# A ninth home for expert weights: the first piece of the first expert is loaded into the work area, and two tensors are moved aside on chip for it

## The chip, the cores and the metric

The kernel runs on one core of one Trainium2 chip. The metric is the device time of one execution in microseconds (us). The core has five engines that run side by side: TensorE (PE, matrix products and transposes), VectorE (DVE), ScalarE (ACT), GpSimd (POOL) and SyncE (SP), which here issues the transfers. Everything is in 32-bit floats.

## The reference, cut to what matters

Two blocks work on 512 tokens of width 1024. The first block ends with a mixture of 16 experts in which every expert picks its 64 best tokens:

```python
def ec_moe(h, router_w, w_gu, w_down):
    b, n, d = h.shape
    cap = EC_CAPACITY_FACTOR * n // N_EXPERTS                 # 64
    logits = jnp.einsum('bnd,de->bne', h, router_w, preferred_element_type=F32)
    aff = jax.nn.softmax(logits, axis=-1)
    gates, idx = lax.top_k(jnp.swapaxes(aff, 1, 2), cap)
    xs = jax.vmap(lambda hb, ib: hb[ib])(h, idx)
    def expert(args):
        xe, wgu, wd = args
        gu = jnp.einsum('bcd,df->bcf', xe, wgu)               # 1024 -> 4096
        ga, up = jnp.split(gu, 2, axis=-1)
        return jnp.einsum('bcf,fd->bcd', jax.nn.silu(ga) * up, wd)   # 2048 -> 1024
    ys = lax.map(expert, (jnp.swapaxes(xs, 0, 1), w_gu, w_down))
    ys = jnp.swapaxes(ys, 0, 1) * gates[..., None].astype(ys.dtype)
    return jax.vmap(lambda ib, yb: jnp.zeros((n, d), yb.dtype).at[ib.reshape(-1)].add(yb.reshape(-1, d)))(idx, ys)
```

Ahead of it stand a mixing block (pooling, a gated linear recurrence, attention) and a cross attention to a memory. Behind it stand a norm and the second block, in which a second sequence, the context (256 tokens), is normed, scaled and shifted, and gives keys and values beside those of the tokens. The second block ends with a product whose result is multiplied by a gate row of 1024 numbers.

## The kernel before, in words

All work is written out by hand for each engine, and semaphores order it. The on-chip memory (SBUF) holds a `ring` of eight slots of 2 MB (128 partitions of 16 KB each), `x_res` (the running sum), `hn` (the normed tokens), a `work_area` (`W`, 10304 columns of 4 bytes) and `extra` (4096 columns).

**Experts.** The 16 experts go in 8 pairs (`PAIRS`). The weights of one expert are 12 pieces of 2 MB: eight of `w_gu` and four of `w_down`, so a pair has 24 pieces and the stage 192. SP loads them in the order of use (`experts_sp`). The first eight pieces go into slots 0 to 7 as the slots come free in the stages ahead of the experts: slots 0 and 1 behind the first output product, 2 and 6 behind the queries of the cross attention, 3, 4 and 5 behind its output product (L1679), slot 7 behind the turned router logits (L1711). From then on piece n goes into slot n mod 8, and its load waits until TensorE has used the piece that lay there before (`slot_free`).

For one pair TensorE (`experts_pe`) gathers the 128 picked tokens by 32 products with one-hot matrices `sel` (L1866; they are 64 instructions in the trace), turns the gate matrix (L1873), and then does for each of the two experts eight pieces of 16 matmul records (L1883), eight transposes (L1891) and four pieces of 16 records (L1903). At the end of a pair the result is spread back by L1912 and added to `x_res` by VectorE (L1981). ScalarE drains half of the gathered tokens (L1931), does the silu (L1936) and a drain (L1938, L1942). VectorE builds the one-hot matrices (L1955, L1961), drains the other half (L1967), copies the turned gates (L1970) and multiplies silu by up (L1974).

**The context ahead of the experts.** `ctx_drain_act` writes the turned context `hcT` (128 x 2048) into W[6656:8704]. `gate_row` lies in W[9264:10288] since the modulation was computed. In the routing stage TensorE multiplies `hcT` by the weights `vb_w`, which lie in `extra` (`values_ctx_pe`, 32 records at L548), and ScalarE copies the result to the first 1024 columns of `extra` (`values_ctx_act`, L426). From there until the keys of the context behind the last pair (`keys_ctx_pe`) `hcT` is only kept; `gate_row` is kept until the last product of the kernel. The columns 1024 to 4095 of `extra` are free in that time. The buffers of the expert stage end at column 6656 of W.

**Behind the experts.** SP goes on with `second_loads`: the weights `lora` (two loads, slot 0), `kb` (slot 1), the gain row `g_row` of the final norm of the first block (slot 6, L3095) and `za` (slot 5). GpSimd, which does nothing in the whole expert stage, then multiplies the first three token tiles by that row (`two_norms_pool`, L2127).

## Time and profile before

| | us |
|---|---|
| three runs, lowest, median, highest | 1829.95, 1831.91, 1832.49 |
| the profiled execution, its own time | 1834.35 |
| the profiled execution, its span | 1831.9 |
| span: TensorE busy | 1686.4 (92%) |
| span: VectorE, ScalarE, GpSimd busy | 588.9, 468.8, 248.7 |
| granted clock of TensorE, mean | 0.988 of full |
| moved by DMA | 484.19 MB, mean 264 GB/s |

The profiled execution took 2.45 us more than its span, and 2.44 us more than the median of the three runs. A line of the profile names an engine, the line of the kernel, the operation, what it wrote and read, how often, and the time. "PE" is a matmul, "PEld" the load of its weights, "SPq" the queue of SyncE with the transfers it issues. The chain of waits follows the work back from the last instruction and says at each step who released it.

### The profile page before, as it was taken

The numbers are of one execution on the slowest core, as the hardware profiler recorded it, in microseconds if no ns is written. First come the engines' busy times: TensorE is split into PE (matmuls) and PEld (weight loads), VectorE is DVE, ScalarE is ACT, GpSimd is POOL, SyncE is SP. The second block draws the span as 40 slices with busy tenths as digits, with TensorE's granted clock in tenths as the row PEclk, the third lists the DMA queues.
The fourth block names the chain that finished last, engine by engine and source line by source line (L and its number), as shares of the span: only waits on it lengthen the run. The fifth ranks groups of instructions, "written<-read, shape, count | busy, mean of one in ns | idle before, by whom it ended". The sixth has DMA issues, their size and how long they took to land.

```text
span 1831.9 us, 21096 instructions
## 1 busy us (share of the span) xinstructions
PE 1686.4 (92%) x8647; PEld 983.8 (54%) x8647; DVE 588.9 (32%) x1061; ACT 468.8 (26%) x865; POOL 248.7 (14%) x116
## 2 busy tenths in 40 slices
PE   7999999989898898888989889889899999999998
PEld 5897586643332432424324243243486448878886
DVE  3986784540200201102002020020266351260074
ACT  4366725310000100001000010010254332353242
POOL 0004511000000000000000000000140574106430
PEclk9999999999999999999999999999999999999999
DMA  9334045349999999999999999999900006202121
GB/s 336 134 129 127 1 161 224 148 174 430 427 429 429 428 429 429 428 428 428 429 429 429 429 428 428 428 429 429 391 1 29 19 1 127 92 2 107 64 118 46
DMA packets 65594, 484.19 MB, mean 264 GB/s; under 512 B 10268, under 2 KB 17909, under 8 KB 39807
## 3 DMA queue, kind: packets, MB, share of 16 engines
q1 hardware_dynamic: 65535, 483.36, 65.1%
q8 instruction: 42, 0.69, 0.2%
q14 instruction: 17, 0.14, 0.0%
HBM read 480.94 MB, written 2.41 MB: 264 GB/s over the span
## 4 chain that ended last, share of the span: by engine, by line
PE 71%; DMA 19%; DVE 4%; issue 2%; ACT 1%; SPq 1%; POOL 1%; POOLq 0%; DVEq 0%; ACTq 0%
PE psum L548 20%; PE psum L1883 17%; DMA ring<-in_expert_w_down 15%; PE psum L1903 6%; PE psum L1866 4%; PE psum L1912 3%; DMA ring<-in_expert_w_gu 3%; PE psum L1546 2%; PE psum L2849 2%; PE psum L700 2%; PE psum L665 2%; PE psum L678 2%; PE psum L2540 1%; PE psum L1679 1%; SPq L3110 1%
## 5 line engine op out<-in xcount | busy, mean ns | idle before, releaser
L1883 PE MATMUL psum<-ring,work_area 128*64 128x512 f32 x2048 | 448.6, 594 | 35.5 <-DMA ring<-in_expert_w_gu 27.6
L1883 PEld LDWEIGHTS psum<-ring,work_area 128*64 128x64 f32 x2048 | 147.9, 137 | 329.6 <-issue 276.8
L1903 PE MATMUL psum<-ring,work_area 128*64 128x512 f32 x1024 | 232.9, 609 | 15.9 <-DMA ring<-in_expert_w_down 13.9
L1974 DVE TENSOR_TENSOR work_area<-psum,work_area 128x512 f32<-128x512 f32 x32 | 20.6, 686 | 593.4 <-ACT work_area L1936 593.4
L1903 PEld LDWEIGHTS psum<-ring,work_area 128*64 128x64 f32 x1024 | 74.8, 140 | 163.0 <-issue 142.8
L2127 POOL TENSOR_TENSOR hn<-x_res,ring 128x1024 f32<-128x1024 f32 x3 | 9.0, 3016 | 1015.7 <-DVE x_res L1981 1015.7
L1936 ACT ACTIVATE work_area<-psum 128x512 f32<-128x512 f32 x32 | 17.4, 594 | 485.6 <-PE psum L1883 485.6
L2039 POOL TENSOR_TENSOR block_lo<-ring,part_hi 128x1024 fp32r<-128x1024 f32 x35 | 86.2, 2471 | 141.9 <-ACT part_hi L2032 141.4
L548 PE MATMUL psum<-h_hi,part_hi 128*128 128x512 f32 x240 | 93.8, 391 | 1.0 <-DVE hn L819 1.0
L1981 DVE TENSOR_TENSOR x_res<-psum,x_res 128x512 f32<-128x512 f32 x64 | 44.3, 691 | 156.3 <-PE psum L1912 156.3
L548 PE MATMUL psum<-h_lo,part_hi 128*128 128x512 f32 x240 | 93.4, 389 | 0.0
L548 PE MATMUL psum<-h_hi,block_lo 128*128 128x512 f32 x240 | 93.4, 389 | 0.0
L1866 PE MATMUL psum<-work_area,hn 128*128 128x128 f32 x512 | 65.6, 294 | 19.0 <-DVE work_area L1955 19.0
L1942 ACT ACTIVATE work_area<-psum 64x512 f32<-64x512 f32 x32 | 18.9, 592 | 249.4 <-PE psum L1903 249.0
L1866 PEld LDWEIGHTS psum<-work_area,hn 128*128 128x128 f32 x512 | 64.1, 209 | 24.8 <-issue 24.8
L1912 PE MATMUL psum<-work_area 128*128 128x512 f32 x128 | 56.8, 597 | 11.2 <-ACT work_area L1942 11.2
L426 ACT ACTIVATE ring<-psum 128x512 f32<-128x512 f32 (+2 forms) x83 | 40.5, 495 | 74.9 <-PE psum L548 60.8
L2670 POOL TENSOR_TENSOR work_area<-work_area 128x1024 f32<-128x1024 f32 x20 | 47.8, 2389 | 81.6 <-ACT work_area L2602 81.5
L548 PEld LDWEIGHTS psum<-h_hi,part_hi 128*128 128x128 f32 x240 | 45.0, 188 | 12.6 <-issue 1.6
L428 DVE COPY ring<-psum 128x512 f32<-128x512 f32 (+1 forms) x47 | 29.6, 638 | 64.4 <-PE psum L548 51.6
L548 PEld LDWEIGHTS psum<-h_hi,block_lo 128*128 128x128 f32 x240 | 45.0, 188 | 9.4
L548 PEld LDWEIGHTS psum<-h_lo,part_hi 128*128 128x128 f32 x240 | 45.1, 188 | 9.2
(491 smaller groups left out, 2706.2 us busy)
## 6 DMA issues: line engine op xcount, KB each, us to landing
ring<-in_expert_w_gu SPq DMA_DIRECT2D x128, 2048.0 KB, 27.7
ring<-in_expert_w_down SPq DMA_DIRECT2D x64, 2048.0 KB, 22.2
ring<-in_w_in SPq DMA_DIRECT2D x12, 2048.0 KB, 8.8
extra<-in_w_mod SPq DMA_DIRECT2D x4, 1536.0 KB, 10.2
ring<-in_w_out SPq DMA_DIRECT2D x3, 2048.0 KB, 13.7
ring<-in_ca_wkv SPq DMA_DIRECT2D x2, 2048.0 KB, 13.1
hn<-in_w_mod SPq DMA_DIRECT2D x2, 1536.0 KB, 6.3
x_res<-in_x SPq DMA_DIRECT2D x2, 1024.0 KB, 14.3
```

Of the source, the lines that this page charges most:

```text
L426: return act.activation(o, i, ACT.Identity, **kw)
L548: ins = pe.matmul(o, l, r, start=(i == 0), stop=(i == len(pairs) - 1))
L665: ins = pe.matmul(at(score_at(u)), q_at(heads[c][j], qt), keys, start=True, stop=True)
L678: ins = pe.transpose(turn_at(m)[:, k * P:(k + 1) * P], weights_from(pbuf[u % np_], m % banks_each * per_turn + k), ident)
L700: ins = pe.matmul(B.at(g)[j * dv:(j + 1) * dv, lo:hi], v, turns_at(n)[:, j, k, lo:hi], start=(i == 0), stop=(i == len(pieces[0]) - 1), ski ...
L1866: ins = pe.matmul(psum[:, GATHER[k // 4], (k % 4) * P:(k % 4 + 1) * P], hn[:, t, k * P:(k + 1) * P], sel[:, t, :], start=(t == 0), stop=(t ...
L1883: ins = pe.matmul(psum[h * 64:(h + 1) * 64, c, :], xsT[:, k, e * CAP:(e + 1) * CAP], w[:, (2 * c + h) * BANK:(2 * c + h + 1) * BANK], star ...
L1903: ins = pe.matmul(psum[n * 64:(n + 1) * 64, 6, :], hidT[b][:, j, h, :], w[:, j, n * BANK:(n + 1) * BANK], start=(q == 0 and j == 0), stop= ...
L1912: pe.matmul(psum[:, bank, :], selgT[:, t * P:(t + 1) * P], ypair[:, n * BANK:(n + 1) * BANK], start=True, stop=True).then_inc(added_full, 1)
L1981: dve.tensor_tensor(o, psum[:, bank, :], o, ALU.add).then_inc(added, 1)
L2039: pool.tensor_tensor(low_part(i), block_view(b)[:, :, c:c + n], high[:].bitcast(F32), ALU.subtract).then_inc(w_split, 1)
L2670: pool_link(pool.tensor_tensor(total, before, pt_mla[i % N_PT], ALU.add))
```

## The change

The buffers of an expert pair move together: `hid` takes the place of `silu_g`, and all of them end at column 5632 of W instead of 6656. The 4096 columns from there, W[5632:9728], become `first_piece`, a home that is used once, for piece 0 of expert 0. It overlaps `hcT` and the first half of `gate_row`. So ScalarE copies both into `extra` behind its copy of the values, SP waits for these two copies and then loads the first piece, and GpSimd copies both back once TensorE has used the piece. The eight first slots take pieces 1 to 8, and from then on piece n goes into slot (n - 1) mod 8. In the first expert the pieces are used in the order 1 to 6, 0, 7. The first pair of TensorE stands ahead of its loop as code of its own, and the loop does seven pairs. The semaphore `ctx_homes` counts the load of `vb_w` (16), the two copies aside, the use of the first piece, and the two copies back.

```diff
         xsT = cut(W, 0, KD, P)
-        silu_g = cut(W, 1024, 2, BANK)
-        hid = cut(W, 2048, 2, BANK)
-        hidT = [cut(W, 3072 + b * 512, 4, 2, CAP) for b in range(2)]
-        sel = cut(W, 4096, T, P)
-        selg = cut(W, 4608, T, P)
-        selgT = W[:, 5120:5632]
-        ypair = W[:, 5632:6656]
+        silu_g = hid = cut(W, 1024, 2, BANK)
+        hidT = [cut(W, 2048 + b * 512, 4, 2, CAP) for b in range(2)]
+        sel = cut(W, 3072, T, P)
+        selg = cut(W, 3584, T, P)
+        selgT = W[:, 4096:4608]
+        ypair = W[:, 4608:5632]
+        first_piece = W[:, 5632:5632 + SLOT]
+        gate_aside, hcT_aside = extra[:, 1024:1024 + D], cut(extra, 2048, KD, CTX)
...
         def values_ctx_pe():
-            pe.wait_ge(sem("vb_w_in"), 16)
+            pe.wait_ge(sem("ctx_homes"), 16)
             for g in g_ctx:
                 B.drained(pe, g)
             for t, g in enumerate(g_vbc):
                 B.acquire(pe, g)
                 B.filled(product(g, B.at(g), [(hcT[:, k, t * P:(t + 1) * P], vb_w[:, k, :]) for k in range(KD)]), g)
+        ASIDE, FIRST_USED, HCT_BACK, GATE_BACK = 16 + 2, 16 + 3, 16 + 4, 16 + 5
         def values_ctx_act():
             B.full(act, g_vbc[-1])
             for t, g in enumerate(g_vbc):
                 B.full(act, g)
                 B.release(copy(act, vb_ctx[:, t, :], B.at(g)), g)
+            copy(act, hcT_aside, hcT).then_inc(sem("ctx_homes"), 1)
+            copy(act, gate_aside, gate_row).then_inc(sem("ctx_homes"), 1)
+        def put_back_pool():
+            pool.wait_ge(sem("ctx_homes"), FIRST_USED)
+            pool.tensor_copy(hcT, hcT_aside).then_inc(sem("ctx_homes"), 1)
+            pool.tensor_copy(gate_row, gate_aside).then_inc(sem("ctx_homes"), 1)
...
-        AHEAD = NSLOT
+        AHEAD = NSLOT + 1
...
+        def piece_slot(n, pair):
+            return (n - 1) % NSLOT, 3 * pair + (n - 1) // NSLOT + 1
         def load_piece(expert, i, s):
             sp.dma_start(piece_target(s, i), piece_source(expert, i)).then_inc(slot_loaded[s], 16)
+        def load_pieces(pair, pieces):
+            for n in pieces:
+                s, use = piece_slot(n, pair)
+                sp.wait_ge(slot_free[s], use - 1)
+                load_piece(2 * pair + n // 12, n % 12, s)
...
-                    sp.dma_start(vb_w, w2[:, C2["vb"]:C2["vb"] + BANK].rearrange("(k p) c -> p k c", p=P)).then_inc(sem("vb_w_in"), 16)
+                    sp.dma_start(vb_w, w2[:, C2["vb"]:C2["vb"] + BANK].rearrange("(k p) c -> p k c", p=P)).then_inc(sem("ctx_homes"), 16)
                 for i in slots:
-                    load_piece(0, i, i)
+                    load_piece(0, i + 1, i)
+            sp.wait_ge(sem("ctx_homes"), ASIDE)
+            sp.dma_start(first_piece, piece_source(0, 0)).then_inc(sem("ctx_in"), 16)
             with sp.Fori(0, PAIRS - 1) as p:
-                for n in range(AHEAD, PIECES + AHEAD):
-                    e, i = n // 12, n % 12
-                    sp.wait_ge(slot_free[n % NSLOT], 3 * p + n // NSLOT)
-                    load_piece(2 * p + e, i, n % NSLOT)
-            for n in range(AHEAD, PIECES):
-                e, i = n // 12, n % 12
-                sp.wait_ge(slot_free[n % NSLOT], 3 * (PAIRS - 1) + n // NSLOT)
-                load_piece(2 * (PAIRS - 1) + e, i, n % NSLOT)
+                load_pieces(p, range(AHEAD, PIECES))
+                load_pieces(p + 1, range(0, AHEAD))
+            load_pieces(PAIRS - 1, range(AHEAD, PIECES))
...
-        def piece(n, p):
-            s = n % NSLOT
-            pe.wait_ge(slot_loaded[s], 48 * p + 16 * (n // NSLOT + 1))
+        def piece(n, p, first):
+            if first and n == 0:
+                pe.wait_ge(sem("ctx_in"), 16 * 2)
+                return first_piece
+            s, use = piece_slot(n, p)
+            pe.wait_ge(slot_loaded[s], 16 * use)
             return slot(s)
+        def piece_done(ins, n, first):
+            if first and n == 0:
+                ins.then_inc(sem("ctx_homes"), 1)
+            else:
+                ins.then_inc(slot_free[(n - 1) % NSLOT], 1)
         before_experts = [B.last(b) for b in range(NBANK)]
+        def pair_pe(p, first):
...
+                order = (1, 2, 3, 4, 5, 6, 0, 7) if first and e == 0 else range(KD)
+                for k in order:
+                    w = piece(12 * e + k, p, first)
+                    for c in range(4):
+                        for h in range(2):
+                            ins = pe.matmul(psum[h * 64:(h + 1) * 64, c, :], xsT[:, k, e * CAP:(e + 1) * CAP],
+                                            w[:, (2 * c + h) * BANK:(2 * c + h + 1) * BANK],
+                                            start=(k == order[0]), stop=(k == order[-1]), skip_group_check=True)
+                    piece_done(ins, 12 * e + k, first)
...
+            pair_pe(0, True)
+            with pe.Fori(0, PAIRS - 1) as p:
+                pair_pe(p + 1, False)
...
         def gu_done(eng, p, e):
-            n = 12 * e + KD - 1
-            eng.wait_ge(slot_free[n % NSLOT], 3 * p + n // NSLOT + 1)
+            s, use = piece_slot(12 * e + KD - 1, p)
+            eng.wait_ge(slot_free[s], use)
         def y_done(eng, p, e):
-            n = 12 * e + 11
-            eng.wait_ge(slot_free[n % NSLOT], 3 * p + n // NSLOT + 1)
+            s, use = piece_slot(12 * e + 11, p)
+            eng.wait_ge(slot_free[s], use)
...
+            pe.wait_ge(sem("ctx_homes"), HCT_BACK)
             pe.wait_ge(block_loaded[HOME[BLOCK["lora"]]], loads_until(BLOCK["lora"]))
...
+            if i == 0:
+                act.wait_ge(sem("ctx_homes"), GATE_BACK)
             B.release(copy(act, kb_ctx[:, 2 * i:2 * i + 2, :], B.at(g).rearrange("p (c q) -> p c q", c=2)), g)
...
             rest_of_y(KD - 1)
+            dve.wait_ge(sem("ctx_homes"), GATE_BACK)
             for i, g in enumerate(g_out3):
...
             ca_wo_pool()
+            put_back_pool()
             two_norms_pool()
```

The body of `pair_pe` that is left out is that of the loop before, with `first` handed on to `piece` and `piece_done`.

**Order, TensorE, where the first pair begins.** Before, in the loop (a row is a line of the kernel, the instruction, what it writes and reads, its shape, the semaphores it waits for):

```order
L1859 UNCONDITIONAL_BRANCH [waits bank_free4,bank_free5,bank_free3,bank_free6,bank_free2,bank_free7,bank_free1,bank_free0]
L1859 ISA
L1863 ISA [waits sel_ready]
L1866 MATMUL psum<-work_area,hn 128x128 [waits added]
...
L1850 ISA [waits xsT_sb_dve,xsT_sb_act]
L1883 MATMUL psum<-ring,work_area 64x512 [waits slot_loaded0]
```

After, ahead of the loop (L1891, L1909 are the lines of the gather and of the `w_gu` product there; the rows with slots 1 to 4 are as these):

```order
L1891 MATMUL psum<-work_area,hn 128x128 [waits bank_free5,bank_free6,bank_free4,bank_free7,bank_free3,sel_ready,bank_free2,added,bank_free1,bank_free0]
...
L1909 MATMUL psum<-ring,work_area 64x512 [waits slot_loaded0,xsT_sb_dve,xsT_sb_act]
...
L1909 MATMUL psum<-ring,work_area 64x512 [waits slot_loaded5]
L1909 MATMUL psum<-ring,work_area 64x512 x7
L1909 MATMUL psum<-work_area 64x512 [waits ctx_in]
L1909 MATMUL psum<-work_area 64x512 x7
L1909 MATMUL psum<-ring,work_area 64x512 [waits slot_loaded6]
...
L1929 MATMUL psum<-ring,work_area 64x512 [waits slot_loaded7,hidT_sb_act]
```

The piece in the work area stands seventh, behind slot 5 and ahead of slot 6; slot 7 now holds the first piece of `w_down`.

**Order, ScalarE, between the routing stage and its loop over the pairs.** The two copies aside stand in one row each, ahead of the loop's table load:

```order
L427 ACTIVATE extra<-psum 128x512 [waits bank_full4]
L427 ACTIVATE extra<-work_area 128x2048
L427 ACTIVATE extra<-work_area 128x1024
L1961 UNCONDITIONAL_BRANCH
L1965 ACT_TABLE_LOAD
L1965 ACTIVATE work_area<-psum,small 128x128 [waits xsT_full]
```

Before, the branch followed the copy out of `psum` at once.

**Order, SyncE, the last loads of the experts and those behind them.** Before:

```order
L1820 DMA ring<-in_expert_w_down 128x4096 [waits slot_free6]
L1820 DMA ring<-in_expert_w_down 128x4096 [waits slot_free7]
L2058 DMA ring<-in_w_in 128x8x160 [waits slot_free0]
L2058 DMA ring<-in_w_in 128x8x256
L2058 DMA ring<-in_w_in 128x8x512 [waits slot_free1]
L3095 DMA ring<-in_final_norm_g 128x1024 [waits slot_free6]
```

After:

```order
L1836 DMA ring<-in_expert_w_down 128x4096 [waits slot_free5]
L1836 DMA ring<-in_expert_w_down 128x4096 [waits slot_free6]
L2092 DMA ring<-in_w_in 128x8x160 [waits slot_free0]
L2092 DMA ring<-in_w_in 128x8x256
L2092 DMA ring<-in_w_in 128x8x512 [waits slot_free1]
L3133 DMA ring<-in_final_norm_g 128x1024 [waits slot_free6]
```

The very last piece now lies in slot 6 instead of slot 7. So the load of the gain row, which goes into slot 6, waits for the use of the last piece where it waited for that of the last but one.

## Rows read from the trace of the kernel before

**Rows 1.** The page, 40 slices of the span: DMA busy tenths and GB/s.

```profile
DMA  9334045349999999999999999999900006202121
GB/s 336 134 129 127 1 161 224 148 174 430 427 429 429 428 429 429 428 428 428 429 429 429 429 428 428 428 429 429 391 1 29 19 1 127 92 2 107 64 118 46
```

**Rows 2.** Stretches: us, busy of PE, PEld, DVE, ACT, POOL, clock, DMA share, GB/s.

```profile
377.00:403.50 26.50, 23.09 (x116) 13.89 (x116) 16.17 (x45) 4.79 (x8) 0.00 (x0) 1.00 0.05 22
403.50:1308.00 904.50, 805.12 (x3756) 318.41 (x3752) 106.47 (x265) 70.64 (x120) 0.00 (x0) 0.98 1.01 427
```

**Rows 3.** Timeline of SP: start, length, line, operation, count.

```profile
356.85 13.92 SPq L1820 DMA_DIRECT2D ring<-in_expert_w_gu  x4
403.55 10.62 SPq L1820 DMA_DIRECT2D ring<-in_expert_w_down  x4
```

**Rows 4.** Timeline of the engines where the first pair begins.

```profile
388.07 1.08 ACT L426 ACTIVATE extra<-psum 128x512 f32<-128x512 f32 x2 [16.84 <-PE psum L548]
389.17 1.28 ACT L1931 ACT_TABLE_LOAD   x1
394.76 1.14 ACT L1931 ACTIVATE work_area<-psum,small 128x128 f32<-128x128 f32 x4 [4.31 <-PE psum L1866]
398.34 1.13 DVE L1967 TENSOR_SCALAR work_area<-psum,small 128x128 f32<-128x128 f32 x4 [5.59 <-PE psum L1866]
```

**Rows 5.** Chain of waits, first two pairs: start, length, what.

```profile
399.70 27.71 PE psum L1883 x128
430.32 13.95 PE psum L1903 x64
508.90 27.71 PE psum L1883 x128
567.99 35.30 DMA ring<-in_expert_w_down
```

**Rows 6.** Timeline, end of the first pair: its last piece.

```profile
485.57 3.65 PE L1903 MATMUL psum<-ring,work_area 128*64 128x512 f32 x16 [0.45 <-DMA ring<-in_expert_w_down]
```

**Rows 7.** Timeline: ScalarE and VectorE operations that bound those of the change.

```profile
428.06 1.29 DVE L1974 TENSOR_TENSOR work_area<-psum,work_area 128x512 f32<-128x512 f32 x2 [28.00 <-ACT work_area L1936]
1330.77 2.96 ACT L2032 ACTIVATE lora_hi<-ring 128x3328 fp32r<-128x3328 f32 x1
1316.00 1.06 ACT L2114 ACTIVATE ring<-x_res 128x1024 f32<-128x1024 f32 x1 [1.34 <-DVE x_res L1981]
1320.42 0.69 DVE L1981 TENSOR_TENSOR x_res<-psum,x_res 128x512 f32<-128x512 f32 x1 [0.17 <-PE psum L1912]
```

**Rows 8.** Groups of GpSimd by form: busy, mean ns of one.

```profile
L2812 POOL TENSOR_TENSOR oa_lo<-ring,oa_hi 128x2048 fp32r<-128x2048 f32 x1 | 4.6, 4609 | 0.0
L3145 POOL MEMSET ring<- 128x2064 f32 x1 | 1.8, 1836 | 0.0
```

**Rows 9.** Chain of waits, end of the experts.

```profile
1273.80 34.38 DMA ring<-in_expert_w_down
1308.23 3.68 PE psum L1903 x16
1319.47 8.97 POOL hn L2127 x3
```

**Rows 10.** Timeline of SP behind the experts, and one issue (KB, us to landing).

```profile
1277.53 30.36 SPq L2058 DMA_DIRECT2D ring<-in_w_in  x3
1307.93 2.15 SPq L3095 DMA_DIRECT2D ring<-in_final_norm_g  x1
ring<-in_final_norm_g SPq DMA_DIRECT2D x1, 512.0 KB, 11.5
```

**Rows 11.** Stretches with the gather of two pairs, and behind the experts.

```profile
970.20:977.70 7.50, 7.45 (x66) 7.46 (x67) 1.89 (x9) 2.43 (x5) 0.00 (x0) 1.00 0.99 422
1087.60:1096.80 9.20, 9.10 (x67) 9.10 (x68) 1.95 (x10) 2.43 (x5) 0.00 (x0) 0.81 1.00 427
1332.00:1832.00 500.00, 483.48 (x2624) 365.74 (x2624) 202.42 (x337) 194.60 (x332) 173.64 (x67) 0.99 0.18 55
```

More of the change, by code:

```diff
@@ new lines, in piece_done @@
+        def piece_done(ins, n, first):
[3 more added lines that the diff above has]
+                ins.then_inc(slot_free[(n - 1) % NSLOT], 1)
+        before_experts = [B.last(b) for b in range(NBANK)]
+        def pair_pe(p, first):
+            pe.wait_ge(sel_ready, 2 * p + 1)
+            pe.wait_ge(added, 2 * T * p + 1)
+            for k in range(KD):
+                for t in range(T):
+                    ins = pe.matmul(psum[:, GATHER[k // 4], (k % 4) * P:(k % 4 + 1) * P], hn[:, t, k * P:(k + 1) * P],
+                                    sel[:, t, :], start=(t == 0), stop=(t == T - 1))
+                if k % 4 == 3:
+                    ins.then_inc(xsT_full, 1)
+            pe.wait_ge(sel_ready, 2 * p + 2)
+            for t in range(T):
+                ins = pe.transpose(psum[:, 7, t * P:(t + 1) * P], selg[:, t, :], ident)
+            ins.then_inc(selgT_full, 1)
+            pe.wait_ge(xsT_sb[0], p + 1)
+            pe.wait_ge(xsT_sb[1], p + 1)
+            for e in range(2):
+                order = (1, 2, 3, 4, 5, 6, 0, 7) if first and e == 0 else range(KD)
[7 more added lines that the diff above has]
+                    piece_done(ins, 12 * e + k, first)
+                for b in range(2):
+                    pe.wait_ge(hid_ready, 4 * p + 2 * e + b + 1)
+                    for j in range(4):
+                        ins = pe.transpose(psum[:, TURN[b], j * P:(j + 1) * P], hid[:, b, j::4], ident)
+                    ins.then_inc(hidT_full, 1)
+                for q in range(4):
+                    b, h = q // 2, q % 2
+                    if h == 0:
+                        pe.wait_ge(hidT_sb[b], 2 * p + e + 1)
+                    if q == 0 and e == 1:
+                        pe.wait_ge(y_sb, 4 * p + 2)
+                    w = piece(12 * e + KD + q, p, first).rearrange("p (j d) -> p j d", j=4)
+                    for j in range(4):
+                        for n in range(2):
+                            ins = pe.matmul(psum[n * 64:(n + 1) * 64, 6, :], hidT[b][:, j, h, :],
+                                            w[:, j, n * BANK:(n + 1) * BANK], start=(q == 0 and j == 0),
+                                            stop=(q == 3 and j == 3), skip_group_check=True)
+                    piece_done(ins, 12 * e + KD + q, first)
+            pe.wait_ge(selgT_sb, p + 1)
+            pe.wait_ge(y_sb, 4 * p + 4)
+            for i, bank in enumerate(ADD_BANKS):
+                t, n = i // 2, i % 2
+                pe.matmul(psum[:, bank, :], selgT[:, t * P:(t + 1) * P], ypair[:, n * BANK:(n + 1) * BANK],
+                          start=True, stop=True).then_inc(added_full, 1)
```

48 lines of the change are left out of this document (removed).

## The prediction

> **What bounds the kernel now.** I read the slices of the page first. From slice 10 to slice 29 the DMA line stands at 9 and the kernel reads 428 to 430 GB/s; before and behind it moves much less [rows 1]. So the expert stage is a stretch with a limit of its own. The table of stretches gives its size: from 403.5 to 1308 us, 904.5 us, the transfer engines are busy throughout (share 1.01), at a mean of 427 GB/s, while TensorE is busy for 805 us of it [rows 2]. The stream of expert pieces sets the time there, not TensorE. Next I looked for where the stream starts. SyncE issues the last of the first eight loads by 370.77 us (356.85 + 13.92) and the next one only at 403.55 [rows 3]; in between, from 377 to 403.5, the transfer engines have a share of 0.05 [rows 2]. That gap is what the change fills. It ends when TensorE has used piece 0: it starts at 399.70 and the eight pieces take 27.71, so one takes 3.46 and slot 0 is free at 403.16 [rows 5]. Last I followed the chain of waits at the other end: it runs through the last `w_down` transfer (1273.80 + 34.38 = 1308.18), TensorE's use of it (3.68) and, from 1319.47, three GpSimd products of 8.97 in all [rows 9]. Behind that, up to 1832, everything works on chip or on loads issued relative to it, and TensorE is busy for 483 of 500 us [rows 11].
>
> **The change part by part.**
>
> *One transfer less behind 403.5 us.* Before, 192 - 8 = 184 pieces follow the restart; now 183. A piece is 128 x 4096 x 4 bytes = 2.097 MB, at 429 GB/s [rows 1] that is 4.89 us. Cross-check: (1308.18 - 403.55) / 184 = 4.92, start of the queue included. I take -4.9.
>
> The Trainium skill ("SBUF — State Buffer", in the section on a bandwidth-pool intuition that's wrong) gives about 358 GB/s between HBM and a core and calls HBM almost always the bottleneck end to end. By it a piece would be worth an estimated 5.9 us. The trace disagrees: 427 GB/s held over 904.5 us [rows 2].
>
> *Does the restart stay where it is?* The first slot is now freed by piece 1, used first: again one piece behind 399.70, so 403.16. The first piece itself is used seventh. VectorE's half of the gathered tokens and ScalarE's half are both waited for at the start, before and after, so the new order costs nothing.
>
> *Two copies aside, ScalarE.* They begin where the copy of the values ends, 388.07 + 1.08 = 389.15 [rows 4]. ScalarE takes 1.06 for 1024 columns and 2.96 for 3328 [rows 7], by the slope between them 1.90 for 2048; with 1.06 for the gate row it is done at 392.1, the table load (1.28) at 393.4, and the gathered tokens come at 394.76 [rows 4]. Cost nothing. Upper bound: 2.96 for the large copy, end at 394.45, still nothing. Beyond that lies a second cover: ScalarE's drain ends at 395.90, VectorE's at 399.47 [rows 4], 3.6 us later, and TensorE waits for both. Only a delay of over 1.3 + 3.6 = 4.9 us would move the restart, one for one.
>
> *The first piece's load.* Issued at 392.1 into an idle queue, 4.9 of transfer, so landed near 397 plus what an issue costs; 6 us are left before the next load starts at 403.55, and TensorE wants the piece only at 399.70 + 6 x 3.46 = 420.5. SyncE's wait for the copies has nothing behind it that could go before 403.16.
>
> *Slots that are freed later relative to the stream.* The stream now wants slot 6 at 403.55 + 6 x 4.89 = 432.9 (free with the eighth use, 427.4) and slot 7 at 437.8. Slot 7 holds the first `w_down` piece, used from 430.32 for 13.95 / 4 = 3.5, so free at 433.8 [rows 5]. Slack 4.0 us; before it was 8.9 there. No hole in the stream, but this is the tightest place.
>
> *Where the gain shows.* Not in the first pair: TensorE waits only 0.45 us for that pair's last piece [rows 6], so there it is nearly the bound itself. It needs 485.12 - 399.70 = 85.4 us from the first piece to the last. In the second pair it starts at 508.90 - 0.45 and would be ready for the last piece at 593.9; that piece lands at 567.99 + 35.30 = 603.29 before [rows 5] and at 598.4 now. From there on TensorE waits for the stream again and the whole 4.9 is in it.
>
> *Two copies back, GpSimd.* From about 423.9 (seven uses). A copy of 2048 columns lies between a fill of 2064 (1.84) and a product of 2048 (4.61) [rows 8]; one of 1024 costs at most 2.99 (8.97 / 3) [rows 9]. I take 4.6 + 3.0 = 7.6 for both, near the row that also reads; GpSimd is idle in the whole stage [rows 2]. They end by 431.5 and are needed behind 1308. What they could disturb is VectorE's product at 428.06. The row for that: a VectorE sum of the same kind, one input from PSUM and one from SBUF, takes 0.69 at 1320.42 while GpSimd works (1319.47 to 1328.44) [rows 7, 9], and the products at 428.06 take 1.29 for two, 0.65 each. So 0. Bound above: if all 7.6 were added to the chain to slot 7, 7.6 - 4.0 = 3.6 would be lost.
>
> The Trainium skill ("SBUF — State Buffer", reading the diagram) has VectorE and GpSimd share one port pair as an exclusive lock, where the later one waits for the whole instruction. If VectorE's copy out of PSUM at the same place were such a case, by that rule up to one copy back (4.6) would be added, 0.6 would be lost, and the sum would be -4.3.
>
> *The tail.* The gain row's load now waits for the use of the last piece: 1303.3 + 3.7 = 1307.0. Before, SyncE was held by the three loads ahead until 1307.89 and issued it at 1307.93 [rows 10], so it is hardly earlier in absolute time. It landed 11.5 us later, at 1319.43 [rows 10], and GpSimd started at 1319.47 [rows 9]: this landing, not the VectorE sum, released it. But those 11.5 us are queue. Behind the last piece lie 128 x 8 x (160 + 256 + 512) x 4 bytes = 3.80 MB and then the row's 0.52 MB, together 4.33 MB in 1319.43 - 1308.18 = 11.25 us, 385 GB/s. Now the three loads keep the queue busy until 1303.3 + 9.9 = 1313.2; the row, issued from 1307.0 to 1309.2 (2.15 as before), is in the queue 4 us ahead of that and lands at 1314.5. So the tail moves by 4.9 as well. The waits added for the copies back are met 880 us before. The gain of a loop turn fewer on TensorE lies beside the stream: 0.
>
> Sum: 1834.35 - 4.9 = 1829.45 for an execution like the profiled one. That one was 2.44 above the median, so the median goes from 1831.91 to 1827.0.
>
> **The rivals.**
>
> 1. *The gain row lands late.* If its landing keeps 11.5 us from its issue, it lands at 1318.5 and GpSimd starts 0.9 us earlier instead of 4.9: 1831.0. For it: its wait moved by one piece. Against it: the bytes ahead of it account for the time.
>
> 2. *The copies back open a hole in the stream at slot 7.* 3.6 of the 4.9 lost: 1830.6. For it: the slack is only 4.0. Against it: the 0.69 beside GpSimd.
>
> 3. *The change doesn't do what it says*: the stream is slowed elsewhere, and an early piece only makes the queue wait for a slot. 1831.9. Against it: a share of 1.01 for 904.5 us, and TensorE's waits in every later pair.
>
> 4. *Slower, by TensorE's clock.* In the gather of one pair the granted clock is 0.81 over 9.20 us where it is 1.00 in another, part of it at 1.2 instead of 2.4 GHz, and 9.10 us are needed instead of 7.45: 1.65 more [rows 11]. In the expert stage that is hidden by the stream; behind it, it isn't. Over the 500 us behind 1332 the clock is 0.99 [rows 11], some 5 us lost, or three such stretches. If the shifted work met three more, the gain would be gone; from there it turns slower, and with six more it is 1831.9 - 4.9 + 9.9 = 1836.9. For it: such stretches come without an edit that causes them. Against it: the work behind 1308 keeps its pattern.
>
> **How the numbers follow.** Forecast 0.74; rivals 1 to 4: 0.08, 0.06, 0.05, 0.07. A measurement of this kernel can tell about 0.2% (3.7 us) from no change. The forecast's own range is one clock stretch and some spread of the runs to both sides, 1825.0 to 1829.0; of its 0.74, 0.04 may measure above 1828.2. Faster: 0.70. Within 0.2%: the rest of the forecast and nearly all of rivals 1 to 3, 0.22. Slower: 0.08. The range reaches from 1824.6 to 1831.6, so that rivals 1 and 2 are in it.
>
> **What would show it.** In the profile after: ScalarE's two copies between 389 and 393; one `w_gu` load into the work area issued near 392; the next load still near 403.5; the DMA share at 1.0 from there on; the last `w_down` landing near 1303.3; GpSimd's products from about 1314.6. Wrong would be: TensorE's first piece later than 400, a dip of the share in the slice around 435, a last piece later than 1304, or the products later than 1315. If all of them hold and the time still doesn't fall, the work behind 1332 took more than its 500 us, and its clock says why.

## The result and the profile after

The changed kernel took 1826.6 us, median of 9 runs (1823.18 to 1828.11), against 1831.91 for the kernel before. The ratio is 0.9970, with a 95% interval from 0.9962 to 0.9979, so 5.5 us less (3.8 to 7.0). The forecast was 1827.0. The profiled execution has a span of 1826.0 us and 1828.11 as its own time; it was 1831.9 and 1834.35 before.

The page of the changed kernel, DMA busy tenths and GB/s in 40 slices, to be held against [rows 1]:

```profile
DMA  9434055359999999999999999999901004203121
GB/s 337 135 130 128 1 162 223 149 204 430 429 427 427 429 427 429 430 427 430 428 428 430 427 430 427 428 430 427 394 1 36 11 3 125 93 3 108 64 116 46
```

The plateau is as high as before. New is the slice ahead of it: 204 GB/s where 174 stood. That is the early piece. In what follows the restart is the first load behind the gap, the one that waits for TensorE to free the first slot. Two stretches of the same kernel (busy time of PE, PEld, DVE, ACT, POOL, then the granted clock, the DMA share and GB/s) answer to [rows 2]:

```profile
377.00:403.50 26.50, 23.08 (x112) 15.10 (x112) 15.16 (x44) 7.54 (x10) 0.00 (x0) 0.94 0.22 83
403.50:1303.00 899.50, 803.70 (x3758) 317.14 (x3754) 106.39 (x265) 70.64 (x120) 2.88 (x2) 0.99 1.00 427
```

In the gap the share rises from 0.05 to 0.22, and behind it the rate is the same 427 GB/s. The bounds of these stretches are chosen; the measured length of the stream, from the restart to the last landing, is 900.28 us (404.11 to 1304.39) instead of 904.63 (403.55 to 1308.18). The timeline of the changed kernel where the first pair begins (start, length, engine, line, operation, count, idle time and releaser), to be held against [rows 3, 4]:

```profile
387.97 2.86 ACT L427 ACTIVATE extra<-work_area 128x2048 f32<-128x2048 f32 x2
389.97 9.01 PE L1891 MATMUL psum<-work_area,hn 128*128 128x128 f32 x64 [2.51 <-DVE work_area L1989]
390.84 1.28 ACT L1965 ACT_TABLE_LOAD   x1
390.85 0.33 SPq L1857 DMA_DIRECT2D work_area<-in_expert_w_gu  x1
395.45 1.14 ACT L1965 ACTIVATE work_area<-psum,small 128x128 f32<-128x128 f32 x4 [3.32 <-PE psum L1891]
399.02 1.12 DVE L2001 TENSOR_SCALAR work_area<-psum,small 128x128 f32<-128x128 f32 x4 [7.31 <-PE psum L1891]
400.25 5.33 PE L1909 MATMUL psum<-ring,work_area 128*64 128x512 f32 x23 [0.83 <-issue]
404.11 0.35 SPq L1836 DMA_DIRECT2D ring<-in_expert_w_down  x1
```

The two copies aside take 2.86 us, and ScalarE then still waits 3.32 for the gathered tokens. The restart is at 404.11, 0.56 later than before, although the gather began 0.92 earlier: here the gather took 9.01 us, with a mean granted clock of 0.81 over it. In the kernel before it took 7.4, in a stretch at full clock:

```profile
390.80:398.40 7.60, 7.51 (x67) 7.51 (x68) 1.97 (x10) 2.43 (x5) 0.00 (x0) 1.00 0.00 0
```

The chain of waits of the changed kernel at the end of the second pair and of the stage, to be held against [rows 5, 9]:

```profile
475.06 13.98 PE psum L1929 x64
...
568.73 30.69 DMA ring<-in_expert_w_down
...
1268.90 35.49 DMA ring<-in_expert_w_down
1304.43 3.68 PE psum L1929 x16
1315.67 8.96 POOL hn L2164 x3
```

In the first pair all 64 `w_down` products of its second expert run without a wait for a transfer, so TensorE bounds it. In the second pair it waits for a last piece that lands at 599.42 instead of 603.29. The very last piece lands at 1304.39 instead of 1308.18, 3.8 us earlier, and GpSimd's products start 3.8 us earlier as well. The span is 5.9 us shorter, so 2.1 came behind that. The rows show where most of it lies: TensorE's turns (transposes) of the normed tokens. The first row is from a third execution of the kernel before (its first has 4.91), the second from the changed kernel.

```profile
1334.26 4.92 PE L531 MATMUL psum<-const_sb,hn 128*128 128x128 f32 x28 [1.66 <-ACT extra L426]
```

```profile
1330.54 3.25 PE L532 MATMUL psum<-const_sb,hn 128*128 128x128 f32 x28 [1.66 <-ACT extra L427]
```

The same 28 turns, behind the same idle 1.66 us, take 4.92 or 3.25.

### The profile page after: what moved, and what is told of

It is laid out like the page before. It is cut to its first block, busy times and chain, and to the rows that moved or that the text cites. A ratio compares the mean times of both kernels' runs of the same rounds, so it can differ in the third digit from the quotient of the medians.

```text
span 1826.0 us, 21106 instructions
## 1 busy us (share of the span) xinstructions
PE 1684.1 (92%) x8647; PEld 982.7 (54%) x8647; DVE 589.3 (32%) x1061; ACT 471.5 (26%) x867; POOL 251.5 (14%) x118
## 4 chain that ended last, share of the span: by engine, by line
PE 75%; DMA 16%; DVE 4%; issue 2%; ACT 2%; POOL 1%; POOLq 0%; DVEq 0%; SPq 0%; ACTq 0%
PE psum L549 22%; PE psum L1909 18%; DMA ring<-in_expert_w_down 13%; PE psum L1929 7%; PE psum L1891 4%; PE psum L1938 3%; DMA ring<-in_expert_w_gu 3%; PE psum L1547 2%; PE psum L2886 2%; PE psum L701 2%; PE psum L666 2%; PE psum L679 2%; PE psum L2577 1%; PE psum L1680 1%; PE psum L2552 1%
## 5 line engine op out<-in xcount | busy, mean ns | idle before, releaser
L1909 PE MATMUL psum<-ring,work_area 128*64 128x512 f32 x2032 | 444.9, 594 | 32.3 <-DMA ring<-in_expert_w_gu 24.6
L1909 PEld LDWEIGHTS psum<-ring,work_area 128*64 128x64 f32 x2032 | 146.7, 137 | 323.8 <-issue 276.1
L2164 POOL TENSOR_TENSOR hn<-x_res,ring 128x1024 f32<-128x1024 f32 x3 | 9.0, 3012 | 888.2 <-DVE x_res L2015 888.2
L1891 PE MATMUL psum<-work_area,hn 128*128 128x128 f32 x512 | 67.3, 299 | 19.1 <-DVE work_area L1989 19.1
L1891 PEld LDWEIGHTS psum<-work_area,hn 128*128 128x128 f32 x512 | 65.8, 214 | 24.9 <-issue 24.9
```

The lines of the kernel that those rows point to most:

```text
L1891: ins = pe.matmul(psum[:, GATHER[k // 4], (k % 4) * P:(k % 4 + 1) * P], hn[:, t, k * P:(k + 1) * P], sel[:, t, :], start=(t == 0), stop=(t ...
L1909: ins = pe.matmul(psum[h * 64:(h + 1) * 64, c, :], xsT[:, k, e * CAP:(e + 1) * CAP], w[:, (2 * c + h) * BANK:(2 * c + h + 1) * BANK], star ...
```

## The experiments

All were timed against the kernel before. The numbers of their traces stand in one table at the end of this section, and each text reads what it needs from it.

**No early load.** The change without its core.

```diff
             sp.wait_ge(sem("ctx_homes"), ASIDE)
+            sp.wait_ge(slot_free[0], 1)
             sp.dma_start(first_piece, piece_source(0, 0)).then_inc(sem("ctx_in"), 16)
```

> The changed kernel, but the load of the first piece waits until TensorE has freed slot 0, so it is the first transfer behind the restart instead of one ahead of it; the copies aside and back, the new slots, the order of use and the straight first pair all stay. Theory (the stream): the gain is the one transfer that no longer stands behind the restart. 184 transfers follow the restart again, the last w_down piece lands at the restart plus 184 x 4.92 = 905 us, and the time is that of the kernel before, 1831.9 within 1.5. Rival (the rest of the change: first pair without register work, fewer loop turns, another pattern of TensorE's clock): the time stays at 1826.6 within 1.

Measured: 1831.09 us against 1831.88, ratio 0.9996 (0.9987 to 1.0005), within what the theory allowed. The first piece is now the restart:

```profile
404.73 0.33 SPq L1858 DMA_DIRECT2D work_area<-in_expert_w_gu  x1
405.45 6.56 SPq L1836 DMA_DIRECT2D ring<-in_expert_w_down  x3
...
1275.32 34.29 DMA ring<-in_expert_w_down
```

The last landing is at 1309.61, 904.88 behind 404.73, so 184 pieces of 4.918. (The restart itself is late in this trace, since the gather took 10.27 us at a low clock.) The gain is gone although the new slots, the order of use, all four copies and the straight first pair are there. The rival falls.

**Half of it early.**

```diff
-            sp.dma_start(first_piece, piece_source(0, 0)).then_inc(sem("ctx_in"), 16)
+            sp.dma_start(first_piece[:, 0:SLOT // 2], piece_source(0, 0)[:, 0:SLOT // 2]).then_inc(sem("ctx_in"), 16)
+            sp.wait_ge(slot_free[0], 1)
+            sp.dma_start(first_piece[:, SLOT // 2:], piece_source(0, 0)[:, SLOT // 2:]).then_inc(sem("ctx_in"), 16)
```

(TensorE waits for both halves before it uses the piece.)

> The changed kernel, but only the first 2048 of the 4096 columns of the first piece are loaded early; the other half waits until slot 0 is free. Theory (the stream): every byte ahead of the restart counts by its time at 429 GB/s, so half a piece, 2.4 us, goes behind the restart again: 1829.0 within 1.5, half way between both kernels. Rival (it is the ninth home that counts, since it lets the stream run one piece ahead): all of the gain stays, 1826.6. Rival (a split load costs of itself): slower than 1830.5.

Measured: 1828.61, ratio 0.9981 (0.9971 to 0.9991), 3.5 us less than before. The restart is the second half at 404.14, the last landing 902.46 behind it. The variant without the early load has 904.88 and the changed kernel 900.1, so this is half way (902.5). Bytes count, not the home as such. The medians are coarser: 3.5 of 5.5 us, with an interval of 1.6 to 5.3.

**The piece in the work area used first.**

```diff
-                order = (1, 2, 3, 4, 5, 6, 0, 7) if first and e == 0 else range(KD)
+                order = range(KD)
```

> The changed kernel, but the first expert uses its pieces in the order 0 to 7, so the piece in the work area comes first and slot 0 is freed one piece of TensorE later. Theory (the stream starts when the first slot is free): restart 3.46 us later, so of the 4.9 only 1.5 are left: 1830.1 within 1.3, with the first load behind the restart issued near 407.3. The piece has landed by 399, so TensorE doesn't wait for it. Rival (the restart doesn't matter, because the stream catches up): 1826.6.

> The changed kernel with the pieces of the first expert in the order 0 to 7, a second time: its first runs had a median of 1827.5 where the stream theory gave 1830.1, while its trace had the restart at 407.98 and the last w_down landing at 1307.85, as that theory has it. Theory (the stream): 1829.5 within 1.5 over both sets of runs, restart 3.5 us or more behind 403.5 in this trace too, last landing at the restart plus 183 x 4.918. Rival (the order doesn't matter where the profiler doesn't watch): 1827 again.

Measured: 1827.51, ratio 0.9974 (0.9963 to 0.9985), and the second time 1829.62, 0.9983 (0.9974 to 0.9992). The first set is faster than the range I had given; the median of both sets together, 1828.5, lies within the second range (1828.0 to 1831.0), near its edge. From the second trace:

```profile
397.46 3.65 PE L1909 MATMUL psum<-work_area 128*64 128x512 f32 x16 [0.86 <-DVE work_area L2001]
400.91 8.35 PE L1909 MATMUL psum<-ring,work_area 128*64 128x512 f32 x38
404.75 3.74 SPq L1836 DMA_DIRECT2D ring<-in_expert_w_down  x2
```

The restart comes behind the second piece: 36.42 us behind the load into slot 7, where it is 33.0 in the traces with the order of the change and no low clock in the gather. So the order is worth 3.4 us of restart, one use of a piece. The times don't show all of that. Both sets, 4.8 and 3.1 us less than before, lie on the side of a smaller gain than the change has (5.5), the first within its noise. But both intervals (2.7 to 6.8 and 1.5 to 4.8) lie above 4.5 - 3.4 = 1.1, which is what the stream alone would leave. The second holds 2.8, which is that plus the 1.7 that these traces can save at the turns; for the first 2.8 is the edge. What made the executions of the first set faster isn't shown by their trace, whose restart (38.13 behind slot 7, low clock in the gather) and landing are those of the theory; it was also the longest execution of that set. So the cost of the other order is shown for the restart, and only in part for the time.

**A long copy aside.**

```diff
+            for i in range(8):
+                copy(act, hcT_aside, hcT).then_inc(sem("ctx_homes"), 1)
+                act.wait_ge(sem("ctx_homes"), 16 + i + 1)
             copy(act, hcT_aside, hcT).then_inc(sem("ctx_homes"), 1)
```

(with the later counts of `ctx_homes` raised by 8)

> The changed kernel, but ScalarE copies the context aside nine times instead of once, 8 x 1.8 = 14.5 us more ahead of its part of the gathered tokens. The cover of the copies aside is then used up: they end at 405.3 instead of 390.8, the table load and the drain at 407.8, so TensorE starts the first expert 8 us later and the restart is near 411.7. Theory (the stream): later by 8 us, one for one, 1834.3 within 1.5. Rival (such a delay is swallowed by the slack of the slots): 1826.5. Rival (the load of the first piece, now near 405.4, fills the wait): 1829.5.

Measured: 1838.73, ratio 1.0032 (1.0019 to 1.0045), 4.4 us more than the 1834.3 I had expected and outside my range. The timeline, and two stretches with the granted clock as the third number from the end:

```profile
387.65 18.39 ACT L427 ACTIVATE extra<-work_area 128x2048 f32<-128x2048 f32 x10
408.55 6.90 PE L1913 MATMUL psum<-ring,work_area 128*64 128x512 f32 x22 [11.24 <-ACT work_area L1969]
414.38 0.35 SPq L1840 DMA_DIRECT2D ring<-in_expert_w_down  x1
```

```profile
396.90:408.50 11.60, 0.41 (x4) 0.17 (x2) 1.72 (x5) 11.44 (x11) 0.00 (x0) 0.73 0.13 30
408.50:412.00 3.50, 3.45 (x8) 1.01 (x10) 0.00 (x0) 1.28 (x2) 0.00 (x0) 0.50 1.00 426
```

The copies took 15.5 us more, not 14.5, and TensorE, idle for 11.24 us, came back at half its clock (0.50, so 1.2 GHz): from its first product to the restart 5.83 us pass instead of 3.86. Together the restart is 45.33 behind the load of slot 7 instead of 33.0, 12.3 later. From the restart to the last landing it is 899.89 us again. So the delay isn't swallowed by slots or by the late first piece; the delay of the restart goes into the end one for one, and the ratios say the same: (1.0032 / 0.9970 - 1) x 1826.6 = 11.4 us. Of the 15.5 us, 10.3 reached TensorE's first piece (39.50 us behind the load of slot 7, 29.16 in the changed kernel's second trace): the other 5.2 were covered. Of the 4.4 us that I missed by, the trace has 2.7 in the restart (414.38 instead of 411.7) and 1.7 in the low clock at the turns behind the experts.

**A long copy back.**

```diff
+            for i in range(4):
+                pool.tensor_copy(hcT, hcT_aside).then_inc(sem("ctx_homes"), 1)
+                pool.wait_ge(sem("ctx_homes"), FIRST_USED + i + 1)
             pool.tensor_copy(hcT, hcT_aside).then_inc(sem("ctx_homes"), 1)
```

(with the counts of `ctx_homes` behind the copies raised by 4)

> The changed kernel, but GpSimd copies the context back five times, so that it works from 424.6 to 435.1 and lies beside VectorE's two products and its copy out of PSUM, between which the first w_down pieces wait. Theory (operations of VectorE with an input in PSUM aren't slowed by GpSimd): the products keep 0.65 us each, the copy 0.69, the time stays at 1826.0 within 1. Rival (a lock of the shared ports): a VectorE operation there waits for a whole copy of 1.9 us or more, slot 7 is free 4 us later or more, and the share of the transfer engines dips near 440; up to 1830.

Measured: 1823.98, ratio 0.9955 (0.9942 to 0.9969): not slower than the changed kernel. It is 1 us below the range that I gave, and its trace doesn't show why: the stream takes 899.83 us and the end 510.5, as in the changed kernel, and that execution, 1827.25, is the longest of the set. In the change as it is the two copies are over (424.57 + 1.89, then 1.04, to 427.44) before VectorE begins at 428.60; here they lie beside its work:

```profile
424.38 7.75 POOL L1757 COPY work_area<-extra 128x2048 f32<-128x2048 f32 x4 [120.07 <-PE psum L1913]
428.42 1.29 DVE L2012 TENSOR_TENSOR work_area<-psum,work_area 128x512 f32<-128x512 f32 x2 [27.86 <-ACT work_area L1974]
430.54 0.69 DVE L2014 COPY work_area<-psum 128x512 f32<-128x512 f32 x1 [0.84 <-PE psum L1921]
432.20 1.89 POOL L1759 COPY work_area<-extra 128x2048 f32<-128x2048 f32 x1
```

It is 1.29 for two products and 0.69 for the copy, the same as in the changed kernel, where GpSimd stands still by then, and the share of the transfer engines stays at 1.00 or above from 425 to 450 us. The Trainium skill ("SBUF — State Buffer", reading the diagram) has the lock strike a VectorE operation that is "in a 2-port perf mode, or with two SBUF inputs". The products here have one input in SBUF and one in PSUM, and weren't held. What I had put beside rival 2 left this condition out and so read the rule too widely. The copy, whose only input is in PSUM, wasn't held either.

**The gain row directly behind the last piece.**

```diff
+            sp.wait_ge(sem("ctx_homes"), HCT_BACK)
+            sp.dma_start(g_early, row_of(a["final_norm_g"], D)).then_inc(sem("g_row_in"), 16)
             for b in range(2):
                 sp.wait_ge(slot_free[b], 3 * PAIRS)
                 load_blocks(b, b + 1)
-            sp.wait_ge(slot_free[6], 3 * PAIRS)
-            sp.dma_start(g_row, row_of(a["final_norm_g"], D)).then_inc(sem("g_row_in"), 16)
             sp.wait_ge(slot_free[5], 3 * PAIRS)
             load_blocks(BLOCK["za"], BLOCK["za"] + 1)
+            sp.wait_ge(slot_free[6], 3 * PAIRS)
+            sp.wait_ge(sem("g_row_in"), 16)
+            sp.dma_start(g_row, row_of(a["final_norm_g"], D)).then_inc(sem("g_row_in"), 16)
```

(`g_early` is extra[:, 3072:4096]; the products L2164 and L2171 read it, and VectorE waits for both loads of the row before it uses the one in slot 6)

> The changed kernel, but the gain row of the norm is loaded once more, into the columns 3072 to 4095 of extra (free since the context was copied back), directly behind the last w_down piece and ahead of the three loads of weights; the products of GpSimd and VectorE read it there. The load into slot 6 stays for the later use, behind za. Theory (the landing of the gain row is what GpSimd waits for): its first product starts 7.8 us behind the last landing instead of 11.3, released by the first token tile. The whole 3.5 isn't won, since TensorE is busy with the context's keys until 23.5 us behind that landing: 1.6 us from ScalarE's rounding of lora, which comes earlier. 1824.7 within 1, end of the span 520.1 behind the last landing instead of 521.7. Rival (all of it is won): 1822.8. Rival (the products aren't on the path): no change, or 1.3 us slower by the bytes ahead of kb.

> The variant with the gain row loaded directly behind the last piece, a second time, beside the changed kernel on the same chip. Theory: 2.4 us less than the changed kernel, as its first trace has it (the end of the span 519.2 behind the last landing instead of 521.6), and 1.7 more where the changed kernel meets the low stretch of the clock that this one, whose TensorE doesn't idle there, can't meet. Ratio to the kernel before 0.995 to 0.9965. Rival (the first measurement was luck): within 1 us of the changed kernel.

Measured: 1821.83, ratio 0.9952 (0.9938 to 0.9965), and 1821.96, 0.9947 (0.9933 to 0.9961), beside 1827.08 for the changed kernel on the same chip. It is faster than both kernels, and than I had expected: the first median is 2.9 us below my 1824.7, nearer to the rival's 1822.8, and the second ratio is just outside my range. From the first trace, GpSimd's products and the chain of waits:

```profile
1308.18 7.01 POOL L2164 TENSOR_TENSOR hn<-x_res,extra 128x1024 f32<-128x1024 f32 x3 [884.50 <-DVE x_res L2015]
```

```profile
1266.06 34.20 DMA ring<-in_expert_w_down
1300.30 3.68 PE psum L1929 x16
1305.35 7.11 PE psum L1938 x16
1312.46 11.25 PE psum L549 x64
1323.71 3.49 PE psum L532 x32
```

The products start 7.92 us behind the last landing (7.8 expected) instead of 11.28, so it was the row that GpSimd waited for. The norm has left the chain of waits, which now runs through TensorE alone. Of the 3.4 us, 2.4 are won (end of the span 519.24 and 519.17 behind the last landing, 521.6 in the changed kernel); I had expected 1.6. ScalarE's rounding of `lora` now ends at 1321.55, before TensorE has the last of the keys (near 1323.7), so it no longer holds up their copy out of PSUM. In the medians the gap is larger, 5.1 us on one chip. In both traces the load into slot 7 was issued at 367.3 and 367.8, ahead of anything this edit touches, where the changed kernel has 369.4 to 370.9. I count the 2.4 us that the traces show as the edit's; the rest of the 5.1 isn't shown to be.

**The kernels themselves again.**

> The changed kernel once more, for a second trace. Theory: the stage up to the last w_down landing gains 4.9 us, and what differs beyond that between two traces is TensorE's clock. 1826.9 within 1; from the landing of the last w_down piece to the end of the span 521.6 to 523.8 us, the more the lower the granted clock behind 1332. Rival: the 2 us less behind the experts are a part of the change, and this trace has them again at the same clock.

> The kernel before, unchanged, for a second trace. So far the changed kernel and its variants are faster by 1 us or so more than the stream explains, and in their traces the work from GpSimd's first product to the end takes 510.4 us six times of eight and 512.1 twice, by one stretch of low clock at TensorE's turns just behind the experts; the one trace of the kernel before has 512.4. Theory (chance): the stretch is there in some executions of either kernel; ratio 1.000 within 0.001, and this trace may have 510.5 or 512.2. Rival (the kernel before has that stretch always, or nearly): 512.2 again. In either case the last w_down piece lands 184 x 4.918 = 904.9 us behind the restart and GpSimd starts 11.28 behind that landing.

> The kernel before, unchanged, for a third trace. Theory (chance): either 510.5 or 512.2 us from GpSimd's first product to the end. Rival (always): 512.2 a third time. Landing of the last piece 904.9 behind the restart, as before.

> The changed kernel a third time. Ratio to the kernel before between 0.9955 and 0.998; the last w_down piece lands 183 x 4.918 = 900.0 us behind the restart. Theory (chance): the low stretch behind the experts may be there, 510.4 or 512.1. Rival (the change removes it): 510.4.

Measured: the changed kernel 1825.44, ratio 0.9965 (0.9953 to 0.9978), and 1827.08, 0.9970 (0.9960 to 0.9981); the kernel before 1831.1, ratio 0.9998 (0.9989 to 1.0007), and 1833.89 in its one run. The first of these lies 0.5 us below the range that I had given (1825.9 to 1827.9). The table, in us, is worked out from the timeline of SP and the chain of waits of each trace:

| trace | load into slot 7 | from there to the restart | restart to last landing | to GpSimd's first product | from there to the end |
|---|---|---|---|---|---|
| before | 370.44 | 33.11 | 904.63 | 11.29 | 512.4 |
| before, second | 365.88 | 34.31 | 904.58 | 11.28 | 512.2 |
| before, third | 370.49 | 33.13 | 904.48 | 11.28 | 512.1 |
| changed | 369.39 | 34.72 | 900.28 | 11.28 | 510.3 |
| changed, second | 370.21 | 33.01 | 899.90 | 11.29 | 510.4 |
| changed, third | 370.90 | 33.03 | 900.13 | 11.28 | 510.4 |
| no early load | 369.01 | 35.72 | 904.88 | 11.27 | 510.4 |
| half early | 371.24 | 32.90 | 902.46 | 11.27 | 510.5 |
| used first | 369.85 | 38.13 | 899.87 | 11.29 | 512.1 |
| used first, second | 368.33 | 36.42 | 900.17 | 11.29 | 510.5 |
| long copy aside | 369.05 | 45.33 | 899.89 | 11.29 | 512.0 |
| long copy back | 370.98 | 32.94 | 899.83 | 11.29 | 510.5 |
| gain row | 367.27 | 33.08 | 899.91 | 7.92 | 511.3 |
| gain row, second | 367.77 | 32.98 | 899.88 | 7.92 | 511.2 |

The third column from the left is 33.0 where the gather has the full clock and the order is that of the change. A low clock in the gather adds 1.2 to 1.7, once 2.7 (no early load), and the other order adds 3.4. The fourth column goes by how many pieces stand behind the restart, within 0.5 us. The last has two values where GpSimd waits for the gain row, 510.4 and 512.1, by the stretch of low clock at the 28 turns. In the third trace of the kernel before and the third of the changed kernel (stretches that hold those turns):

```profile
1334.00:1338.00 4.00, 3.74 (x19) 3.77 (x20) 2.58 (x9) 3.42 (x9) 4.00 (x1) 0.57 0.00 0
```

```profile
1330.00:1334.00 4.00, 3.78 (x32) 3.74 (x33) 3.12 (x9) 3.61 (x10) 4.00 (x1) 1.00 0.00 0
```

The kernel before has it three times of three; the changed kernel never in three, the traces of its variants that still wait for the gain row twice in six. "The change removes it" falls, since variants with the whole change have it. "Pure chance" isn't ruled out, but makes three of three beside two of nine an unlikely draw. What decides it stays open. TensorE's idle time just before the turns is the same 1.66 us in both kernels.

## Why the prediction was right

**The bound, and one transfer less.** Right in kind. The stage is the stream: four kernels that move the restart or the number of transfers behind it end where restart + pieces x 4.92 says. Rival 3 falls with that: the gain goes and comes with the bytes ahead of the restart, and the share of the transfer engines is 1.00 over the whole stream. The size was a little off: 900.1 instead of 904.56 us, means of three traces each, so 4.5 instead of 4.9. Most of the difference seems to lie in the rest of the change, which I had put at nothing. The variant without the early load has as many pieces behind the restart as the kernel before, and takes 904.88, 0.3 more; between it and the changed kernel, which differ in the early load alone, a piece is worth 4.8. That is one trace, and traces of one kernel differ by up to 0.4. Some 0.15 of it may be the code of the straight first pair, an estimate from the instruction queue (46 packets and 0.75 MB instead of 42 and 0.69) at 427 GB/s.

**The restart.** It stayed where it was relative to the load of slot 7, 33.0 against 33.1; that the order 1 to 6, 0, 7 is needed for this was shown by using the piece first.

**The copies aside.** 2.86 us against 2.96, hidden. With 15.5 us more the cover was used up: it was 5.2 us, close to the 4.9 forecast. My price for that case, one for one from there on, left out that TensorE's clock was at its lower level behind the wait, 2 us here.

**The first piece's load.** Issued at 390.85 and landed 7.7 us later, at 398.6; the sum had 4.9 and a cost of the issue that it left open. The piece is used 22 us later, from 420.87.

```profile
work_area<-in_expert_w_gu SPq DMA_DIRECT2D x1, 2048.0 KB, 7.7
```

**Slots, and where the gain shows.** As forecast: nothing in the first pair, then the second pair's last piece at 599.4 against 598.4. Of that 1.0, 0.56 is the later restart; the rest is already the smaller gain of the stream (195.3 us behind the restart against 199.7 before, 4.4 less).

**The copies back.** I took 4.6 for 2048 columns, near the product; it was 1.89, at the fill's end of the range (1.84), and 1.04 for 1024. The step had no weight: VectorE wasn't slowed even beside a long copy. Rival 2 falls.

**The tail.** Right: the gap from the last piece to GpSimd stayed. The gain row's landing:

```profile
1278.69 25.57 SPq L2092 DMA_DIRECT2D ring<-in_w_in  x3
1308.13 0.34 SPq L3133 DMA_DIRECT2D ring<-in_final_norm_g  x1
...
ring<-in_final_norm_g SPq DMA_DIRECT2D x1, 512.0 KB, 7.5
```

It was issued at nearly the same absolute time as before (1307.93, [rows 10]) and landed in 7.5 us instead of 11.5, at 1315.6, since less stood ahead of it: 11.24 behind the last piece, as before (11.25). Rival 1 falls. The variant with the early row shows that this landing is what GpSimd waited for, where the chain had named VectorE's sum.

**TensorE's clock.** Rival 4 named the stretch and its price (1.65) rightly and its direction wrongly for these traces. The kernel before loses 1.7 us more there than the changed one in three traces of three. With 4.5 from the stream that makes 6.2; the three measurements of the changed kernel give 5.5, 6.4 and 5.5. So the close hit of the median, 1826.6 against 1827.0, is in part luck: it holds a stream term that was 0.4 too large and, in the traces, a term of the clock that I had at zero. With the stream's 4.5 alone it would have been 1827.4, still inside the range.

**The signs of being wrong.** Three of the four that I named came in the profiled execution, though the time fell: TensorE's first piece at 400.25 (later than 400), the last landing at 1304.39 (later than 1304), the products at 1315.67 (later than 1315). The second trace of the changed kernel has none of them (399.37, 1303.12, 1314.41), the third all three (400.07, 1304.06, 1315.34). The marks were times from the start of the execution. They moved with the load of slot 7, at 369.4 to 370.9 us in these traces, and in the profiled one with the low clock in the gather. Times counted from that load and from the restart would have told the change from this spread.

## What to carry to other kernels

When a stage is one stream at full rate, its end is the moment the stream starts plus bytes over rate: look for idle transfer time ahead of it, and for anything on chip that can hold another piece, even once and even at the price of moving tensors aside with idle engines. A wait that is released at the same absolute time can still be met earlier, since a transfer's time to landing can be mostly the queue ahead of it, as for the gain row here. And when a small transfer gates the next stage, put it directly behind the last large one.

## What the runs showed of the hardware

TensorE's granted clock falls for short stretches, in both kernels and in all variants. One cost 1.6 to 1.7 us in the gather or at the turns, and 2.9 us in the gather of the variant without the early load. One lies between 366 and 378 us in 13 of the 14 traces (not in the second of the kernel before); those in the gather and at the turns behind the experts come in some traces only. TensorE's idle time just ahead of the turns, 1.66 us, is the same with and without one. After 11.24 us of idling it came back at 0.50. Transfers of 2 MB with rows of 16 KB held 427 to 430 GB/s for 900 us; those behind, with rows of 0.6 to 4 KB, came to 385 (4.33 MB in 11.25 us). A GpSimd copy of 2048 columns on chip takes 1.89 us, much less than its product of two inputs (4.61, [rows 8]).
